# A streaming-encoder layer on eight cores: three more raw weight buffers, other rounding buffers, other places for roundings, and an MLP input transposed back in pieces

## The chip, the cores and the metric

The kernel runs on the eight cores of one Trainium2 chip. All cores run the same program; each computes its own 128 of the 1024 rows of the output and reads all weights from HBM for itself. The metric is the device time in microseconds (us) of the slowest core, as the median of several executions.

## The reference

One encoder layer in float32 with D = 1024, 1024 tokens, 256 memory tokens and an MLP four times as wide. Only the last two parts matter here:

```python
xn = rmsnorm(h); proj = xn @ w_in          # pool channels, q, k, v
h = h + (g_a * y_a + g_b * y_b) @ w_out    # pooling branch and differential attention, gated
# cross attention: 4 heads of 256, 256 memory tokens
cq = rmsnorm(h) @ w_cq;  ck, cv = rmsnorm(mem) @ w_ckv
o  = softmax(cq @ ck.T / 16) @ cv
h  = h + o @ w_co
# MLP
h  = h + square(relu(rmsnorm(h) @ w_ff1)) @ w_ff2
return rmsnorm(h)
```

## The kernel before

**Weights as units.** Every weight matrix is cut into units of 512 KB (128 partitions x 1024 float32). There are 170, numbered in the order in which TensorE (PE) uses them. The last are: 90 to 97 `cv`, 98 to 105 `co` (`w_co`), 106 to 137 `up` (`w_ff1`), 138 to 169 `down` (`w_ff2`). In `co` and in the first two halves of `up` the units go in the order of `PAIR`: (0,0) (0,1) (1,0) (1,1) (0,2) (0,3) (1,2) (1,3), where (i, j) is the output half i and the pair j of input tiles. So `up` (0,0) is 106, (0,1) 107, (1,0) 108, (1,1) 109, (0,2) 110.

**Four steps for each unit.** The queue of SyncE (SP) loads it into a raw buffer (`w_raw`, L700). ScalarE (ACT) rounds it to fp32r (`w_hi`, L1236; a rounding). VectorE (DVE) subtracts the rounding from the raw value (`w_lo`, L1594; a split). PE multiplies three times, hi by hi, lo by hi and hi by lo (L854 to L856), with two input tiles for each unit of 512 columns: six matmuls. A raw buffer is free for its next load when its unit is split. A buffer pair for hi and lo is free when PE has read its unit.

**Who sets the order.** `RAW_POOLS` and `SPLIT_POOLS` list which buffers exist for which units and after which step. `_slots` gives each unit the buffer that comes free first. On SP all loads stand in one queue in the order of units; one that waits for its buffer holds up all behind it. On ACT and DVE the roundings and splits stand between the other instructions, in an order written into the program: `high_for(step, ahead)` and `split_for(step, ahead)` emit those of all units that PE has needed by that step and `ahead` more (from `SPLIT_AHEAD`, and 2 more on ACT, where no number is given), and stop at a unit whose buffers come free only after that step. Engines take their instructions in order, so an instruction that waits holds up all behind it.

**Around the change.** The order on PE is: `cq`, `cv`, cross scores, transposes of the probabilities (`cross probs`), `cross out` 0, the rest of `cv`, transposes of `cross out` 0 (`cross cols` 0), `co` with `cross out` 1 and its transposes between. After `co` (1,2) PE transposes the first half of the residual h (`h mlp` 0), which DVE has just written (`add_to_h`, L1948). DVE multiplies the transposes by the gain into `scaled_t` (`scaled_columns`, L1908), ACT rounds that to `act_t_hi` (`scaled_high`, L1481), DVE makes `act_t_lo` (`scaled_low`, L1916), and `up` can begin. The second half (`h mlp` 1) is transposed after `up` (0,1), and `up` (0,2) is the first that needs it. Each half of `up` is followed by transposes of the previous one's squared ReLU (`ff`).

Of the kernel before, what the change touches and what calls it, by code (L numbers as in the profile page):

```python
# [24 lines left out]
F32 = mybir.dt.float32  # L25
F32R = mybir.dt.float32r
ALU = mybir.AluOpType
# [4 lines left out]
P = 128  # L32
# [9 lines left out]
CDH = D // CHEADS  # L42
# [326 lines left out]
def _slots(pools, free):  # L369
# [23 lines left out]
    (7, 1, FIRST["b", 1], END, ("heads", 1)),  # L393
    (8, 2, FIRST["ck", 3], END, ("merged", 1)),
    (10, 4, FIRST["b", 0], FIRST["cv", 0] + 4, ("attend", HEADS - 1)),
    (14, 4, FIRST["up", 0] + 2, END, ("cv", 1, 3)),
]
SPLIT_POOLS = [
    (0, 4, 0, END, None),
# [1 line left out]
    (13, 1, FIRST["q", 0], FIRST["k", 1], ("k", 0, 0, 1)),  # L401
    (14, 1, FIRST["q", 0], FIRST["k", 1], ("k", 0, 1, 1)),
    (4, 4, FIRST["b", 0] + 2, FIRST["up", 0] + 8, ("u", GROUPS - 1, 1)),
    (8, 2, FIRST["up", 0], END, ("cross scores", 1)),
    (10, 2, FIRST["up", 0], END, ("cross out", 1)),
]
RAW_SLOTS = 18


def _split_at(u):  # L410
# [19 lines left out]
def build(nc, t, out):  # L430
    ctx = ExitStack()
    with ctx:
# [118 lines left out]
        FLIP = keep("flip", [P, P])  # L551

        for start, count in ((offset_of["own_t"], 1), (offset_of["spare_0"], 2), (offset_of["attn_out"], 1),
                             (offset_of["gates"], 2), (64 * KB, 4), (32 * KB, 4)):
            for i in range(count):
                WR.append(at(f"w_raw_{len(WR)}", [P, KT * P], start + i * slot_bytes))

# [17 lines left out]
        def sem(name):  # L575
            return ctx.enter_context(nc.semaphore(name))
# [55 lines left out]
        pooled_lo = [sem(f"pooled_lo_{g}") for g in range(GROUPS)]  # L632
        mem_scaled = sem("mem_scaled")
        scaled_t = sem("scaled_t")
        merged = sem("merged")
        cross_neg = sem("cross_neg")
        ff_squared = sem("ff_squared")
# [8 lines left out]
        SQUARES += [("head", h) for h in range(MEM_AT, HEADS)]  # L646
        SQUARES += [(n, i) for n in ("h1", "h2", "h3") for i in range(3 if n == "h3" else 2)]
        SQUARED = {n: i + 1 for i, n in enumerate(SQUARES)}
        SCALED = {n: i + 1 for i, n in enumerate([(n, i) for n in ("mixed", "h cross", "h mlp") for i in range(2)])}

        def in_sbuf(*what):

# [3 lines left out]
        def tiles(ap):  # L656
            return ap.rearrange("p (k c) -> p k c", c=P)

        def high_taken(*what):

            bank, _, n = BANK[what]
            return bank_hi[bank], n + 1
# [177 lines left out]
        def _(pe):  # L840
# [135 lines left out]
            def half(name, i, a, ready=None, lo=0, hi=4):  # L976

                for j in range(lo, hi):
                    if ready and j % 2 == 0:
                        wait_taken(ready, j // 2)  # L980
                    linear((name, i), j, UNIT[(name, i), j], *a)

# [235 lines left out]
        def _(act):  # L1218
# [21 lines left out]
            def finished(*step, ahead=None):  # L1240
                if DONE[step] >= DONE["scores", HEADS - 1, 0]:
                    high_for(*step, ahead=ahead)
                act.wait_ge(tensor_done, DONE[step])
# [63 lines left out]
            def columns_high(dst, *what, scale=1.0):  # L1307
                finished(*what)
                signal_high(A(dst, PS[BANK[what][0]].rearrange("p (k c) -> p k c", c=P), ACT.Copy, scale=scale), *what)
# [164 lines left out]
            for i in range(2):  # L1474
                take(NAT[1][:, i * HALF:(i + 1) * HALF], "mix", i, step=("mix", i))

            def scaled_high(a, *what):
                high_for(*what)
                act.wait_ge(scaled_t, SCALED[what])
                i = what[1]  # L1480
                signal_high(A(AH[a][:, 4 * i:4 * i + 4, :], T32[:, i, :].rearrange("p (k c) -> p k c", c=P),  # L1481
                              ACT.Copy), *what)
# [24 lines left out]
            def cv_out(i):  # L1507
                finished("cv", i, 3)
                for m in range(2):
                    signal_high(A(CVH[:, m, i * HALF:(i + 1) * HALF], PS[BANK["cv", i, m][0]], ACT.Copy), "cv", i, m)  # L1510
# [14 lines left out]
            for i in range(2):  # L1525
                if i:
                    cv_out(1)
                finished("cross out", i)
                act.wait_ge(cross_recip, i + 1)
                bank = BANK["cross out", i][0]  # L1530
                for cl in range(2):
                    c = 2 * i + cl
                    ins = A(NAT[1][:, c * CDH:(c + 1) * CDH], PS[bank][:, cl * CDH:(cl + 1) * CDH], ACT.Copy,
                            scale=CRL[:, c:c + 1])
                ins.then_inc(bank_free[bank], 1)
                columns_high(AH[1][:, 4 * i:4 * i + 4, :], "cross cols", i)
            for i in range(2):
                h_square("h2", ("co",), C_H2, i)
                scaled_high(0, "h mlp", i)

            def ff_high(i):
                columns_high(FTH[:, 4 * i:4 * i + 4, :], "ff", i)
# [26 lines left out]
        def _(dve):  # L1569
# [11 lines left out]
            def split_for(*step, ahead=None):  # L1581


                nonlocal split
                needed = NEEDS[DONE[step] - 1]
                if ahead is None:
                    ahead = SPLIT_AHEAD.get(step[0], 2)
                while split < min(len(UNITS), needed + ahead):
                    slot, after = SPLIT[split]
                    if after > DONE[step]:  # L1590
                        break
                    by_act, count = high_count(split)
                    dve.wait_ge(w_hi_act if by_act else w_hi, count)
                    V.tensor_tensor(WL[slot][:], WR[RAW[split][0]][:], WH[slot][:].bitcast(F32),  # L1594
                                    ALU.subtract).then_inc(w_lo, 1)
                    split += 1
                assert split >= needed + min(ahead, 0), step
# [5 lines left out]
            def bank_of(*what):  # L1603
                return PS[BANK[what][0]]
# [298 lines left out]
            def scaled_columns(gain, *what):  # L1903

                i = what[1]
                finished(*what)
                scaled = tiles(T32[:, i, :])
                V.tensor_tensor(scaled, tiles(bank_of(*what)),  # L1908
                                CC[:, gain + 4 * i:gain + 4 * i + 4].unsqueeze(2).broadcast_to([P, 4, P]),
                                ALU.mult).then_inc(scaled_t, 1)  # L1910

            def scaled_low(a, *what):
                i = what[1]
                ks = slice(4 * i, 4 * i + 4)
                dve.wait_ge(*high_taken(*what))
                signal_free(V.tensor_tensor(AL[a][:, ks, :], tiles(T32[:, i, :]), AH[a][:, ks, :].bitcast(F32),  # L1916
                                            ALU.subtract), *what)
# [27 lines left out]
            def add_to_h(job, i, last):  # L1945
                c = slice(i * HALF, (i + 1) * HALF)
                finished(job, i, last)
                signal_free(V.tensor_tensor(H[:, c], bank_of(job, i), H[:, c], ALU.add), job, i)  # L1948
# [31 lines left out]
            for i in range(2):  # L1980
                ks = slice(4 * i, 4 * i + 4)
                columns_low(PTH[:, ks, :], PTL[:, ks, :], "cross probs", i)
            split_for("cv", 1, 3)
            for i in range(2):
                if i:
                    cv_splits(1)
                    split_for("co", 0, 1, ahead=5)
                ks = slice(4 * i, 4 * i + 4)
                columns_low(AH[1][:, ks, :], AL[1][:, ks, :], "cross cols", i)
            for i in range(2):  # L1990
                add_to_h("co", i, 3)
                scaled_columns(V_MLP, "h mlp", i)
                scaled_low(0, "h mlp", i)
            split_for("up", 1, 1)
            variance_of_h("h2", C_H2)

# [78 lines left out]
```

## Time and profile before

| | |
|---|---|
| median of 3 runs | 522.36 us (521.95 to 578.39) |
| profiled execution, its own time | 522.84 us |
| span of its slowest core (core 5) | 521.0 us; the eight cores 514.7 to 521.0 us |
| PE busy | 487.2 us (94%) |
| DVE busy | 368.0 us (71%) |
| ACT busy | 285.5 us (55%) |
| moved by DMA | 106.87 MB, mean 205 GB/s |

The profile is one execution, told for core 5 unless another is named. Times in the trace are counted from the start of that core's span. The profiled execution's own time is 1.8 us above its longest span. A busy PE is not PE at its peak: its matmuls overlap, and the time between the starts of two matmuls tells more than the length of one.

### The profile page before, as it was taken

The page shows a single profiled execution, that of the slowest core. Times are in us where ns is not written, and L with a number is a line of the kernel's source. Part 1 is how long each engine was busy: PE and PEld are TensorE (multiplying, and loading weights), DVE is VectorE, ACT ScalarE, POOL GpSimd, SP SyncE. Part 2 cuts the span into 40 slices and gives each one's busy share as a digit, 9 for nine tenths or more (in the row PEclk, how much of TensorE's full clock was granted, in tenths as well). Part 3 has the DMA queues.
Part 4 walks back from the last instruction along what each step waited for, and adds up shares of the span by engine and source line. Part 5 has one row for each costly group of instructions (what it writes and reads, how often), then busy time and mean ns, then how long its engine had stood idle before and what let it go on. Part 6 is the DMA issues. An engine that isn't in the chain of part 4 may idle for free.

```text
span 521.0 us, 7266 instructions; the slowest of 8 cores (514.7 to 521.0 us)
## 1 busy us (share of the span) xinstructions
PE 487.2 (94%) x2810; PEld 421.5 (81%) x2810; DVE 368.0 (71%) x463; ACT 285.5 (55%) x423; POOL 84.1 (16%) x64
## 2 busy tenths in 40 slices
PE   0799999999999999999999899999998999999894
PEld 0588878899888998789989797789887878887673
DVE  0789996783457525770189879989785589969694
ACT  1782353331233114842257698676685579987573
POOL 0203331351142512240141100000000010000010
PEclk9999999999999999999999999999999999999999
DMA  6993606542166415483089799999993999999981
GB/s 160 274 318 96 174 29 189 149 147 81 29 175 171 153 42 111 116 225 115 1 201 289 202 314 319 332 298 320 319 282 119 281 310 308 294 326 302 302 285 47
DMA packets 65347, 106.87 MB, mean 205 GB/s; under 512 B 3321, under 2 KB 25210, under 8 KB 65058
## 3 DMA queue, kind: packets, MB, share of 16 engines
q1 hardware_dynamic: 63874, 103.98, 68.4%
q10 hardware_dynamic: 1440, 2.45, 1.4%
q8 instruction: 22, 0.36, 0.3%
q14 instruction: 11, 0.09, 0.0%
HBM read 103.75 MB, written 2.66 MB: 204 GB/s over the span
## 4 chain that ended last, share of the span: by engine, by line
PE 59%; DVE 16%; DMA 8%; issue 6%; ACT 6%; SPq 2%; POOL 1%; POOLq 0%; ACTq 0%; DVEq 0%
PE bank L854 17%; PE bank L856 17%; PE bank L855 16%; DVE w_lo L1594 8%; DMA w_raw<-in_w_ff 6%; PE transpose_banks L879 3%; DMA w_raw<-in_w_in 2%; ACT w_hi L1236 2%; PE bank L940 2%; SPq L707 1%; PE score_banks L925 1%; PE score_banks L924 1%; DVE x_t_squared L1661 1%; DVE x_t_squared L1659 1%; ACT x_t_squared L1267 1%
## 5 line engine op out<-in xcount | busy, mean ns | idle before, releaser
L1594 DVE TENSOR_TENSOR w_lo<-w_raw,w_hi 128x1024 fp32r<-128x1024 f32 x170 | 206.9, 1254 | 27.9 <-POOL w_hi L783 14.0
L1236 ACT ACTIVATE w_hi<-w_raw 128x1024 fp32r<-128x1024 f32 x128 | 129.9, 1053 | 25.7 <-DMA w_raw<-in_w_ff 12.0
L854 PE MATMUL bank<-w_hi,x_t_hi 128*128 128x256 f32 (+1 forms) x288 | 86.8, 301 | 1.1 <-DVE w_lo L1594 1.1
L856 PE MATMUL bank<-w_hi,x_t_lo 128*128 128x256 f32 (+1 forms) x288 | 84.9, 295 | 0.0
L855 PE MATMUL bank<-w_lo,x_t_hi 128*128 128x256 f32 (+1 forms) x288 | 84.9, 295 | 0.0
L783 POOL TENSOR_SCALAR w_hi<-w_raw 128x1024 fp32r<-128x1024 f32 x38 | 47.4, 1256 | 129.3 <-PE bank L856 92.1
L854 PE MATMUL bank<-x_t_hi,w_hi 128*128 128x512 f32 x128 | 52.0, 406 | 16.7 <-DVE x_t_lo L1651 15.5
L854 PEld LDWEIGHTS bank<-w_hi,x_t_hi 128*128 128x128 f32 x288 | 55.1, 191 | 3.5 <-DVE w_lo L1594 1.3
L855 PEld LDWEIGHTS bank<-w_lo,x_t_hi 128*128 128x128 f32 x288 | 55.1, 191 | 1.6 <-issue 0.5
L856 PEld LDWEIGHTS bank<-w_hi,x_t_lo 128*128 128x128 f32 x288 | 55.1, 191 | 1.3
L1731 DVE CUSTOM_DVE_ANT_0 scores<-score_banks,bias_tile 128x1024 f32<-128x1024 f32 x16 | 19.6, 1225 | 51.0 <-PE score_banks L925 50.5
L855 PE MATMUL bank<-x_t_lo,w_hi 128*128 128x512 f32 x128 | 50.8, 397 | 0.0
L856 PE MATMUL bank<-x_t_hi,w_lo 128*128 128x512 f32 x128 | 50.7, 396 | 0.0
L854 PE MATMUL bank<-w_hi,act_t_hi 128*128 128x512 f32 (+1 forms) x120 | 47.4, 395 | 1.1 <-DVE act_t_lo L1916 0.8
L1298 ACT ACTIVATE values<-bank,rstd 128x256 f32<-128x256 f32 x32 | 13.3, 471 | 61.4 <-PE bank L856 60.8
L856 PE MATMUL bank<-w_hi,act_t_lo 128*128 128x512 f32 (+1 forms) x120 | 46.0, 383 | 0.0
L855 PE MATMUL bank<-w_lo,act_t_hi 128*128 128x512 f32 (+1 forms) x120 | 45.9, 383 | 0.0
L854 PEld LDWEIGHTS bank<-x_t_hi,w_hi 128*128 128x128 f32 x128 | 24.6, 192 | 22.8 <-DVE w_lo L1594 15.5
L1304 ACT ACTIVATE scores<-scores,neg_max 128x1024 f32<-128x1024 f32 x16 | 18.4, 1153 | 28.4 <-DVE neg_max L1731 28.4
L827 POOL TENSOR_TENSOR rstd<-variance,lambda_parts 128x1 f32<-128x1 f32 (+1 forms) x4 | 6.0, 1490 | 166.5 <-DVE variance L1628 150.8
L1286 ACT ACTIVATE keys_hi_lo<-bank 64x512 fp32r<-64x512 f32 x16 | 9.5, 591 | 39.8 <-DVE bank L1685 39.8
L856 PEld LDWEIGHTS bank<-x_t_hi,w_lo 128*128 128x128 f32 x128 | 24.6, 192 | 5.4
(213 smaller groups left out, 947.1 us busy)
## 6 DMA issues: line engine op xcount, KB each, us to landing
w_raw<-in_w_ff SPq DMA_DIRECT2D x64, 512.0 KB, 13.3
w_raw<-in_w_in SPq DMA_DIRECT2D x32, 512.0 KB, 10.6
w_raw<-in_w_gate SPq DMA_DIRECT2D x16, 512.0 KB, 11.2
w_raw<-in_w_ckv SPq DMA_DIRECT2D x16, 512.0 KB, 14.1
x_t<-in_x_keys_t SPq DMA_DIRECT2D x8, 512.0 KB, 12.6
bias_tile<-row_scratch SPq DMA_DIRECT2D x8, 512.0 KB, 6.0
w_raw<-in_w_b_proj SPq DMA_DIRECT2D x8, 512.0 KB, 12.6
w_raw<-in_w_a_proj SPq DMA_DIRECT2D x8, 512.0 KB, 13.0
```

Of the source, the lines that this page charges most:

```text
L783: nc.gpsimd.tensor_scalar(WH[slot][:], WR[RAW[u][0]][:], 1.0, 1.0, ALU.mult, ALU.mult).then_inc(w_hi, 1)
L854: mm(acc, ah, bh, start=start, stop=False)
L855: mm(acc, ah, bl, start=False, stop=False)
L856: return mm(acc, al, bh, start=False, stop=stop)
L879: ins = nc.tensor.transpose(bank[:, c:c + n], tile, IDN[0:n, 0:n])
L940: ins = mm(acc[:, 0:P], AT[:, i, :], VS[:, 2 * i + h % 2, :], start=(i == 0), stop=(i == ST - 1))
L1236: A(WH[slot][:], WR[RAW[high][0]][:], ACT.Copy).then_inc(w_hi_act, 1)
L1286: A(KS[0:DH, 0, r], PS[half][0:DH, :], ACT.Copy)
L1298: ins = A(VS[:, 2 * n:2 * n + 2, :], tiles(PS[BANK["v", pair, j][0]])[:, 2 * i:2 * i + 2, :], ACT.Copy, scale=RS[:, C_X + n:C_X + n + 1])
L1304: A(PM[:, m, :], PM[:, m, :], ACT.Exp, scale=-1.0, bias=NM[:, h % 2, m:m + 1], accum_out=LS[:, h, m:m + 1]).then_inc(exp_done, 1)
L1594: V.tensor_tensor(WL[slot][:], WR[RAW[split][0]][:], WH[slot][:].bitcast(F32), ALU.subtract).then_inc(w_lo, 1)
L1731: signal_free(V.tensor_tensor_reduce(out=PM[:, m, :], in0=SC[:, :], in1=BT[:], scale=-(DH ** -0.5), scalar=3e38, op0=ALU.add, op1=ALU.min, ...
```

## The change

It touches buffers and the order of instructions from the last `cv` units to the start of the MLP; what is computed stays.

- **Raw buffers.** Three more (`RAW_SLOTS` 21): number 18 lies where the cross probabilities lie and is free after their transposes; 19 and 20 lie on the transposed probabilities (hi and lo) and are free after `cross out` 1. Buffers 14 to 17, free after the last `cv` unit, are offered from `up` (2,1) on and no more from the third unit of `up`.
- **Buffers for hi and lo.** Pair 8 and 9 is offered from `co` (0,2) on, not from `up` (0,0).
- **Places of roundings and splits**, and the MLP's first half in two pieces of 256 columns.

What the planner's rule gives for the loads, worked out from the listing:

```
unit            waits, before             waits, after
106 to 109      splits of 96 to 99        the same
110             last cv unit on PE        cross probs transposed on PE
111 to 114      last cv unit (111 to 113) splits of 100 to 103
                split of 100 (114)
115 to 118      splits of 101 to 104      last cv unit on PE
119, 120        splits of 105, 106        cross out 1 on PE
121 to 126      splits of 107 to 112      splits of 104 to 109
127 and on      split of 14 earlier       split of 17 earlier
```

And for the units that each place emits:

```
ACT, at:        before            after
cross out 0     -                 102, 103 (ahead of reading cross out 0)
cross cols 0    -                 104, 105 (ahead of rounding cross cols 0)
cv 1            102 to 105        -
co 0 (square)   106, 107, 108     106, 107, 108
h mlp 0         109               -
co 1 (square)   110               109, 110
h mlp 1         111, 112          111, 112
DVE, at:        before            after
cv 1            100 to 103        100 to 102; then after cross cols 0: 103
co 0 (add)      105, 106          105, 106
h mlp 0         107               -
co 1 (add)      108               107, 108
h mlp 1         109, 110          109, 110
```

On DVE unit 104 stands after the split of cv's product in both. The core of the diff:

```diff
-    (14, 4, FIRST["up", 0] + 2, END, ("cv", 1, 3)),
+    (14, 4, FIRST["up", 2] + 1, END, ("cv", 1, 3)),
+    (18, 1, FIRST["up", 0] + 4, END, ("cross probs", 1)),
+    (19, 2, FIRST["up", 2] + 5, END, ("cross out", 1)),
...
-    (8, 2, FIRST["up", 0], END, ("cross scores", 1)),
+    (8, 2, FIRST["co", 0] + 4, END, ("cross scores", 1)),
...
             def half(name, i, a, ready=None, lo=0, hi=4):
-                    if ready and j % 2 == 0:
+                    if ready == "h mlp" and i == 0 and j == 0:
+                        pe.wait_ge(mlp_lo, 1)
+                    elif ready == "h mlp" and i == 0 and j == 1:
+                        wait_taken(ready, 0)
+                    elif ready and j % 2 == 0:
...
+            def mlp_high():                                     # ACT
+                high_for("h mlp", 0, ahead=0)
+                for p in range(2):
+                    act.wait_ge(scaled_t, SCALED["h mlp", 0] - 1 + p)
+                    ins = A(AH[0][:, 2 * p:2 * p + 2, :], T32[:, 0, p * CDH:(p + 1) * CDH]..., ACT.Copy)
+                    if p == 0:
+                        ins.then_inc(mlp_hi, 1)
+                signal_high(ins, "h mlp", 0)
...
+                    high_for("cross out", 0, ahead=8)
                 finished("cross out", i)
...
+                    high_for("cross cols", 0, ahead=9)
                 columns_high(AH[1][:, 4 * i:4 * i + 4, :], "cross cols", i)
...
-            split_for("cv", 1, 3)                               # DVE
+            split_for("cv", 1, 3, ahead=5)
...
-            for i in range(2):
-                add_to_h("co", i, 3)
-                scaled_columns(V_MLP, "h mlp", i)
-                scaled_low(0, "h mlp", i)
+            add_to_h("co", 0, 3)
+            split_for("h mlp", 0, ahead=0)
+            dve.wait_ge(tensor_done, DONE["h mlp", 0])
+            for p in range(2):
+                V.tensor_tensor(tiles(T32[:, 0, p * CDH:(p + 1) * CDH]), ..., ALU.mult).then_inc(scaled_t, 1)
+            dve.wait_ge(mlp_hi, 1)
+            V.tensor_tensor(AL[0][:, 0:2, :], ..., ALU.subtract).then_inc(mlp_lo, 1)
+            dve.wait_ge(*high_taken("h mlp", 0))
+            signal_free(V.tensor_tensor(AL[0][:, 2:4, :], ..., ALU.subtract), "h mlp", 0)
+            add_to_h("co", 1, 3)
+            scaled_columns(V_MLP, "h mlp", 1)
+            scaled_low(0, "h mlp", 1)
```

## Rows read from the trace of the kernel before

**Rows 1.** Page: busy tenths of the DMA engines, 40 slices of 13 us.

```profile
DMA  6993606542166415483089799999993999999981
```

**Rows 2.** Waits of PE, 380 to 521 us: total, times, longest.

```profile
PE bank L854 <- DVE w_lo L1594: 2.2, 3, 1.4
PE score_banks L854 <- DVE act_t_lo L1635: 1.9, 1, 1.9
PE bank L854 <- DVE act_t_lo L1916: 0.8, 1, 0.8
```

**Rows 3.** Busy time of the engines by stretches; last: granted clock, DMA share, GB/s.

```profile
392.00:397.00 5.00, 5.00 (x29) 4.39 (x28) 3.56 (x4) 1.45 (x4) 0.00 (x0) 1.00 0.60 224
397.00:402.00 5.00, 5.00 (x25) 3.83 (x23) 1.10 (x1) 2.68 (x4) 0.00 (x0) 1.00 0.01 3
402.00:406.00 4.00, 2.12 (x10) 1.75 (x10) 3.64 (x6) 2.68 (x4) 0.00 (x0) 1.00 0.62 141
...
485.00:500.00 15.00, 12.84 (x53) 9.35 (x53) 11.24 (x10) 9.88 (x11) 2.20 (x1) 1.00 1.01 307
```

**Rows 4.** Waits of SP's queue, 380 to 521 us.

```profile
SPq L700 <- PE bank L856: 15.1, 1, 15.1
```

**Rows 5.** SP's queue in order of time, 383 to 412 us: start, length, what.

```profile
383.16 3.77 SPq L700 DMA_DIRECT2D w_raw<-in_w_ff  x4
...
402.07 8.51 SPq L700 DMA_DIRECT2D w_raw<-in_w_ff  x9
```

**Rows 6.** ACT in order of time; in brackets: idle before, and what ended it.

```profile
396.13 0.84 ACT L1533 ACTIVATE natural<-bank,cross_recips 128x256 f32<-128x256 f32 x2 [3.52 <-PE bank L856]
...
399.82 3.88 ACT L1236 ACTIVATE w_hi<-w_raw 128x1024 fp32r<-128x1024 f32 x4
...
509.69 1.06 ACT L1236 ACTIVATE w_hi<-w_raw 128x1024 fp32r<-128x1024 f32 x1 [0.21 <-DMA w_raw<-in_w_ff]
```

**Rows 7.** DVE in order of time, 392 to 425 us.

```profile
393.36 2.35 DVE L1594 TENSOR_TENSOR w_lo<-w_raw,w_hi 128x1024 fp32r<-128x1024 f32 x2
400.90 2.36 DVE L1594 TENSOR_TENSOR w_lo<-w_raw,w_hi 128x1024 fp32r<-128x1024 f32 x2 [5.19 <-ACT w_hi L1236]
...
415.28 1.22 DVE L1594 TENSOR_TENSOR w_lo<-w_raw,w_hi 128x1024 fp32r<-128x1024 f32 x1
416.47 0.69 DVE L1908 TENSOR_TENSOR scaled_t<-transpose_banks,columns 128x512 f32<-128x512 f32 x1
...
420.21 2.35 DVE L1594 TENSOR_TENSOR w_lo<-w_raw,w_hi 128x1024 fp32r<-128x1024 f32 x2
...
423.86 0.69 DVE L1916 TENSOR_TENSOR act_t_lo<-scaled_t,act_t_hi 128x512 fp32r<-128x512 f32 x1 [0.70 <-ACT act_t_hi L1481]
```

**Rows 8.** PE in order of time, 403 to 514 us.

```profile
403.92 0.50 PE L854 MATMUL score_banks<-w_hi,act_t_hi 128*128 128x512 f32 x1 [1.88 <-DVE act_t_lo L1635]
...
415.84 0.60 PE L879 MATMUL transpose_banks<-columns,residual 128*128 128x128 f32 x4
...
418.61 0.50 PE L854 MATMUL bank<-w_hi,act_t_hi 128*128 128x512 f32 x1 [0.78 <-DVE act_t_lo L1916]
...
424.70 0.41 PE L854 MATMUL bank<-w_hi,act_t_hi 128*128 128x512 f32 x1
...
466.06 0.48 PE L854 MATMUL bank<-w_hi,ff_t_hi 128*128 128x512 f32 x1
...
513.57 0.39 PE L855 MATMUL bank<-w_lo,ff_t_hi 128*128 128x512 f32 x1
513.80 0.39 PE L856 MATMUL bank<-w_hi,ff_t_lo 128*128 128x512 f32 x1
```

**Rows 9.** Groups by line and shape: busy, mean ns, idle before.

```profile
L2017 DVE TENSOR_TENSOR residual<-bank,residual 128x256 f32<-128x256 f32 x2 | 0.8, 420 | 2.2 <-PE bank L856 2.2
...
L1252 ACT ACTIVATE h_squared<-residual 128x256 f32<-128x256 f32 x2 | 0.8, 416 | 4.0 <-DVE residual L2017 3.9
```

**Rows 10.** Core 3, one stretch; columns as in the third group.

```profile
404.00:408.00 4.00, 4.00 (x13) 3.10 (x12) 2.25 (x3) 0.28 (x1) 0.00 (x0) 0.57 0.98 255
```

More of the change, by code:

```diff
@@ L403 @@
     (4, 4, FIRST["b", 0] + 2, FIRST["up", 0] + 8, ("u", GROUPS - 1, 1)),
-    (8, 2, FIRST["up", 0], END, ("cross scores", 1)),
+    (8, 2, FIRST["co", 0] + 4, END, ("cross scores", 1)),
     (10, 2, FIRST["up", 0], END, ("cross out", 1)),
 ]
-RAW_SLOTS = 18
+RAW_SLOTS = 21
 def _split_at(u):
@@ L553, in build @@
         for start, count in ((offset_of["own_t"], 1), (offset_of["spare_0"], 2), (offset_of["attn_out"], 1),
-                             (offset_of["gates"], 2), (64 * KB, 4), (32 * KB, 4)):
+                             (offset_of["gates"], 2), (64 * KB, 4), (32 * KB, 4), (104 * KB, 1), (114 * KB, 2)):
             for i in range(count):
@@ L634, in build @@
         scaled_t = sem("scaled_t")
+        mlp_hi = sem("mlp_hi")
+        mlp_lo = sem("mlp_lo")
         merged = sem("merged")
@@ L648, in build @@
         SQUARED = {n: i + 1 for i, n in enumerate(SQUARES)}
-        SCALED = {n: i + 1 for i, n in enumerate([(n, i) for n in ("mixed", "h cross", "h mlp") for i in range(2)])}
+        SCALED = {n: i + 1 for i, n in enumerate([(n, i) for n in ("mixed", "h cross") for i in range(2)])}
+        SCALED["h mlp", 0] = SCALED["h cross", 1] + 2
+        SCALED["h mlp", 1] = SCALED["h cross", 1] + 3
         def in_sbuf(*what):
@@ L1475, in _ @@
                 take(NAT[1][:, i * HALF:(i + 1) * HALF], "mix", i, step=("mix", i))
+            def mlp_high():
+                high_for("h mlp", 0, ahead=0)
+                for p in range(2):
+                    act.wait_ge(scaled_t, SCALED["h mlp", 0] - 1 + p)
+                    ins = A(AH[0][:, 2 * p:2 * p + 2, :], T32[:, 0, p * CDH:(p + 1) * CDH].rearrange("p (k c) -> p k c", c=P),
+                            ACT.Copy)
+                    if p == 0:
+                        ins.then_inc(mlp_hi, 1)
+                signal_high(ins, "h mlp", 0)
             def scaled_high(a, *what):
@@ L1527, in _ @@
                     cv_out(1)
+                else:
+                    high_for("cross out", 0, ahead=8)
                 finished("cross out", i)
@@ L1535, in _ @@
                 ins.then_inc(bank_free[bank], 1)
+                if i == 0:
+                    high_for("cross cols", 0, ahead=9)
                 columns_high(AH[1][:, 4 * i:4 * i + 4, :], "cross cols", i)
@@ L1538, in _ @@
                 h_square("h2", ("co",), C_H2, i)
-                scaled_high(0, "h mlp", i)
+                if i == 0:
+                    mlp_high()
+                else:
+                    scaled_high(0, "h mlp", 1)
             def ff_high(i):
@@ L1989, in _ @@
                 columns_low(AH[1][:, ks, :], AL[1][:, ks, :], "cross cols", i)
-            for i in range(2):
-                add_to_h("co", i, 3)
-                scaled_columns(V_MLP, "h mlp", i)
-                scaled_low(0, "h mlp", i)
+            add_to_h("co", 0, 3)
+            split_for("h mlp", 0, ahead=0)
+            dve.wait_ge(tensor_done, DONE["h mlp", 0])
+            for p in range(2):
+                V.tensor_tensor(tiles(T32[:, 0, p * CDH:(p + 1) * CDH]), tiles(bank_of("h mlp", 0)[:, p * CDH:(p + 1) * CDH]),
+                                CC[:, V_MLP + 2 * p:V_MLP + 2 * p + 2].unsqueeze(2).broadcast_to([P, 2, P]),
+                                ALU.mult).then_inc(scaled_t, 1)
+            dve.wait_ge(mlp_hi, 1)
+            V.tensor_tensor(AL[0][:, 0:2, :], tiles(T32[:, 0, 0:CDH]), AH[0][:, 0:2, :].bitcast(F32),
+                            ALU.subtract).then_inc(mlp_lo, 1)
+            dve.wait_ge(*high_taken("h mlp", 0))
+            signal_free(V.tensor_tensor(AL[0][:, 2:4, :], tiles(T32[:, 0, CDH:]), AH[0][:, 2:4, :].bitcast(F32),
+                                        ALU.subtract), "h mlp", 0)
+            add_to_h("co", 1, 3)
+            scaled_columns(V_MLP, "h mlp", 1)
+            scaled_low(0, "h mlp", 1)
             split_for("up", 1, 1)
```

## The prediction

> **What bounds the kernel now.** I read the page's slices first. From slice 29 on (365 us) PE is nearly full, and so are the DMA engines, with one dent at 390 to 404 us [rows 1]. The waits of PE from 380 us on then say what is left to win: 4.9 us in five waits, two of them once each for the columns of `cross cols` and `h mlp`, three for splits of weights [rows 2]. So PE sets the end of this part, and only what moves its stream forward counts. The idle time of ACT or DVE counts nothing by itself.
>
> Three places matter; each has its cause on another engine.
>
> *The dent.* DMA moves 224 GB/s in 392 to 397 us, nothing in the next five and little until 406 [rows 3]. SP had issued units 106 to 109 by 387 us and the next nine from 402.07 on [rows 5]; between, its queue waits 15.1 us for PE [rows 4]. That is unit 110, whose buffer is free after the last `cv` unit. Idle DMA time: 0.40 x 5 + 0.99 x 5 + 0.38 x 4 = 8.5 us.
>
> *The start of `co`.* PE waits 1.88 us for `act_t_lo` [rows 2, 8]. That stands on DVE behind the splits of 102 and 103, for which DVE had been waiting 5.19 us [rows 7]. ACT did their roundings only at 399.82, four in a row without a wait for a load, though it had been idle for 3.52 us before it read `cross out` 0 [rows 6].
>
> *The tail.* In 485 to 500 us DMA is full at 307 GB/s and PE busy for 12.84 of 15 us [rows 3]. A unit of 524 KB takes 1.71 us at that rate. PE needs six matmuls 0.23 us apart [rows 8], 1.37 us. ACT still waits for a load at the last rounding, at 509.69 [rows 6]. The last 32 units are bound by loads, and the dent at 400 is paid for there.
>
> **The change part by part.**
>
> *A. Roundings 102 to 105 earlier.* They go into ACT's idle time: two at `cross out` 0 beginning near 392.6, two after its reading ends near 397.0. Four in a row took 3.88 us [rows 6], so a pair takes 2.0 and is done by 394.7, ahead of the 396.13 at which PE's result arrived, and by 399.1, where the transposes end. The cover needs the loads: about 1.1 MB (two units) still came after 392 us [rows 3] and these are the last of 98 to 109, that is 108 and 109, so 102 to 105 had landed. Of DVE's splits only 102 is left ahead of `act_t_lo`, and it is done by 397. PE has its matmuls of the last `cv` unit until 401.9, and `act_t_lo` is ready near 400.6. The wait goes: -2.0 us (1.88 and the longer first matmul). What is late next is `cross out` 1, which needs `cv_lo`. Now the split of 103 stands ahead of that and fits into the wait for PE. Bounds: 0 to -2.1.
>
> *B. First MLP half in pieces.* Before, PE's transposes end at 416.44 and `up` begins at 418.61 [rows 8]: 2.17 us for three instructions of 512 columns. A 256-column one takes 0.42 us on either engine [rows 9], so a third of each pair is cut: 3 x 0.42 and three hand-overs of 0.06 make 1.45. `up` begins 0.7 us earlier after the transposes. The wait for the second piece is covered by (0,0) on PE.
>
> The row of the 512-column piece on DVE is 0.69 us [rows 7], against 2 x 0.42 for two halves [rows 9], so pieces cost DVE 0.15 a pair. The Trainium skill, "VectorE: DVE Perf Modes", section "The TRN2 errata — SBUF-src ops pay a fixed extra latency per instruction", advises tiles of 512 elements or more, since each small tile pays the bubble anew. By that rule alone the two DVE pairs would make this part 0.3 us slower; by the rows the path is 0.7 shorter, since the first piece is handed on early.
>
> *C. Splits moved behind the first half.* Before, the split of 107 ran at 415.28 and was over when the transposes came [rows 7]: it cost nothing. Now 107 and 108 stand behind both pieces and ahead of the residual of the second half, and 109, 110 behind that as before. DVE's chain from the end of the transposes T: pieces, with the wait for ACT, to T + 1.85; two splits 2.35; the residual 0.65; two splits 2.35; scaling 0.65; ACT 0.7; `act_t_lo` 0.69. Sum T + 9.25 for `up` (0,2). Before it was 424.70 - 416.44 = T + 8.26 [rows 8]. So B and C together cost +1.0: what the pieces win at `up` (0,0), PE gives back as short waits ahead of (0,1), ahead of the second transposes, and some 1.2 us ahead of (0,2). If the splits overlap better than I add them, B keeps its 0.7. Bounds: -0.7 to +1.2. I take +1.0, since rows 7 have each term at its length. Behind the waiting DVE instruction (for `mlp_hi`) stand exactly these splits, and SP waits for them with loads 124 to 126. It loses nothing by that, since those are then more than ten units ahead of PE.
>
> On ACT 109 and 110 move behind the pieces. Their splits come 3 us later: covered.
>
> *D. Loads into the dent.* Unit 110 waits only for the transposes of the probabilities, near 391.6; 111 to 113 for the splits of 100 to 102, at 394.6, 395.8 and, by A, 397. Four units of 1.71 us fill 6.8 us of the 8.5. Unit 114 waits for 103 until 402, with four units behind it that were bound to that time anyway. 119 and 120 follow at 406. Until the end the loads run some 7 us ahead, less about 1 us where they wait for buffers near 417 us (124 on, for the splits in C). The last rounding would be possible near 503.5, while PE wants it near 506. PE then sets the end of `down` alone. Its unhindered length: from 424.70 to 466.06 are 28 units and 7 groups of transposes, 41.36 us [rows 8]. At 1.37 for a unit that leaves 0.43 for a group. `down` is 32 x 1.37 + 0.43 = 44.3, against 466.06 to 514.03 (the last start and 0.23) = 48.0. So D gives -3.7. Bounds: 0 (another limit of the loads) to -3.7. I take -3.6, nearly all of it, since about 2 us are in hand.
>
> The row of the tail, 307 GB/s with all cores loading [rows 3], makes a unit 1.71 us. The Trainium skill, "HBM Reference", section "Specifications (TRN2)", gives each core of a pair about 358 GB/s when both stream. By an estimate from that page a unit would take 1.46 us, next to PE's 1.37; the dent would then be worth little and D near 0, which is the first rival below.
>
> *Around it.* RAW and hi/lo pools change nothing for units below 102, and what lies behind PE's last matmul (some 7 us) stays. SP issues the same loads, DVE two pairs more by halves, ACT one.
>
> **Sum.** A -2.0, B and C +1.0, D -3.6: -4.6 us on core 5. On core 3 (span 520.0) the idle time of 2 us was followed by 4 us at a granted clock of 0.57 [rows 10], that is mostly at 1.2 instead of 2.4 GHz. That costs some 1.7 us more, which go with the wait. So no core should stay behind. Against the profiled execution's own 522.84 that makes 518.2; that execution lay 0.5 above the median, so I forecast **518.0 us** on the median's scale.
>
> **The rivals.**
>
> *Loads not the limit (first rival).* The dent is filled, but the tail's stalls stay: the rate falls since all cores take more at once, or SP's new waits (103, then 107 on) open another dent. Against it: ten units are then in the buffers instead of five, and rows 3 show a full DMA only from 406 on. Then only A, B and C are left: -1.0, 521.4 us.
>
> *The moved splits cost nothing (second).* C overlaps with PE's own work, and pieces keep their gain: -2.0 - 0.7 - 3.7 = -6.4, 516.0 us. For it: DVE is idle before T. Against it: each of the four splits is 1.2 us of a chain without slack.
>
> *The clock (third, slower).* The change turns one wait of 2 us into three short ones within 7 us, at `up` (0,1), at the second transposes and at (0,2). Core 3 shows that the clock can fall behind such a wait [rows 10]; core 5 shows that it need not. If it fell after each, for as long as there, it would cost 3 x 1.7 = 5.1 us: -4.6 + 5.1 = +0.5, 522.9 us, slower than before. It decides from three falls on; one fall leaves 519.7. Against it: each wait is shorter than the one on core 3.
>
> That the change does not do what it says I see only for the third buffer group: 19 and 20 come free at 406, after the dent.
>
> **How the numbers follow.** Forecast 0.60 (516.8 to 519.8), first rival 0.14, second 0.13, third 0.07; 0.06 for what I don't see. The range takes in the second rival and the first, with the bounds of B and C: 515.5 to 521.9. Two per cent, 10.4 us, is about what a measurement of this kernel can tell from no change. All cases named lie within it: 0.93. Faster by more would need more than all waits of PE from 380 us on: 0.03. Slower by more: 0.04, from what I don't see.
>
> **What would show it.** A: `co` begins right behind `cv`, with no wait over 0.3 us, near 401.9. B: `up` (0,0) within 1.5 us of the end of the transposes. C: PE waits ahead of (0,2) for `act_t_lo`, about 1 us, and starts it near 423.7. D: DMA busy from 392 to 402 us, no wait of ACT for a load behind 470 us, no wait of PE for a split there, and PE's last matmul near 509.5. The prediction is wrong if the tail's waits for splits stay, if DMA has another dent near 415 to 425 us that reaches PE, or if the granted clock falls in the start of `up`.

## The result

| | before | after |
|---|---|---|
| median of 4 runs | 522.74 us | 518.49 us (518.28 to 518.95) |
| ratio, 95% interval | | 0.9927 [0.9915, 0.9939] |
| profiled execution, its own time | 522.84 us | 518.95 us |
| span of its slowest core | 521.0 us (core 5) | 517.1 us (core 6) |
| spans of the eight cores | 514.7 to 521.0 us | 512.7 to 517.1 us |

The change is worth 0.7%; that is under 2%, but its interval is well clear of 1. One of before's four executions (578.39 us) and the profiled one of experiment 1 ran in the chip's slower state; the ratios leave such executions out, and without it before's median is 522.36 us. The profile after is told for its slowest core, core 6.

Since the slowest core differs, the two traces are best laid over each other at one event. I take the start of PE's first matmul of `cross out` 0 and call it X. From there I measured stages of PE's stream on every core, as starts of matmuls in PE's timeline; the last matmul is counted to 0.23 us behind its start. The first column of numbers is core 5 of before, on which the prediction was worked out; the others are medians over the eight cores.

```
us                                 before,   before,   after,
                                   core 5    8 cores   8 cores
X to co                             9.42      9.42      7.38
co to the transposes of h mlp 0    11.92     11.92     11.78   (13.49 on cores 3, 6, 7 of before)
transposes to up (0,0)              2.77      2.77      2.02
up (0,0) to the second transposes   2.88      2.88      3.21
second transposes to up (0,2)       3.21      3.21      4.26
up (0,2) to down                   41.36     41.36     41.47
down to its last matmul            47.97     46.15     44.28   (before: 44.26 to 47.97)
X to the last matmul              119.53    118.33    114.41   (after: 114.37 to 114.44)
last matmul to the end of the span  7.01      7.03      6.97
X itself, from the span's start   394.50    394.25    393.26   (after: 391.34 to 395.74)
```

After the change every core needs the same 114.4 us from X on. What still separates the cores is X, that is work ahead of the change: core 6 is the slowest because its X is the latest.

The DMA slices of the page, as in [rows 1]. The dent behind slice 29 is no longer empty (slice 30 is a 9, 31 an 8).

```profile
DMA  7995517451165513384059699999989799999961
```

Waits of PE from 380 to 521 us on core 6 (total, times, longest). Of five waits in [rows 2] one is left, for the `act_t_lo` of the second MLP half.

```profile
PE bank L860 <- DVE act_t_lo L1944: 0.8, 1, 0.8
```

The stretches of [rows 3] on core 6, in the same columns. DMA moves 296 GB/s where it moved 3, and PE is never without work in 402 to 406 us. A smaller dent is left there (share 0.35). In the tail DMA has a share of 0.93 here and of 0.53 to 0.83 on the other cores, and PE is full.

```profile
392.00:397.00 5.00, 5.00 (x33) 4.43 (x32) 3.77 (x6) 3.37 (x6) 0.00 (x0) 1.00 0.92 282
397.00:402.00 5.00, 5.00 (x27) 4.15 (x27) 1.89 (x3) 3.33 (x5) 0.00 (x0) 1.00 0.91 296
402.00:406.00 4.00, 4.00 (x20) 3.34 (x19) 3.07 (x4) 1.09 (x2) 0.00 (x0) 1.00 0.35 75
485.00:500.00 15.00, 15.00 (x68) 12.43 (x67) 14.62 (x13) 12.00 (x13) 3.35 (x1) 1.00 0.93 325
```

Waits of SP's queue for PE in the same part, against 15.1 us in [rows 4]: 5.0 us for the transposes of the probabilities (unit 110) and 1.5 us for a later one. The queue also waits for splits, before as after. The third line is for 398 to 405 us alone: its longest wait, 4.5 us, is that of unit 114 for the split of 103, and it makes the smaller dent.

```profile
SPq L706 <- PE transpose_banks L885: 5.0, 1, 5.0
SPq L706 <- PE bank L862: 1.5, 1, 1.5
SPq L706 <- DVE w_lo L1622: 5.3, 2, 4.5
```

ACT in order of time (as [rows 6]): two roundings ahead of the reading of `cross out` 0 and two behind it, then `act_t_hi`. The last row is the last rounding of the kernel, 6.6 us earlier than in [rows 6] (7.8 us earlier counted from X).

```profile
393.73 2.01 ACT L1246 ACTIVATE w_hi<-w_raw 128x1024 fp32r<-128x1024 f32 x2
...
397.37 0.84 ACT L1556 ACTIVATE natural<-bank,cross_recips 128x256 f32<-128x256 f32 x2 [1.63 <-PE bank L862]
398.10 2.00 ACT L1246 ACTIVATE w_hi<-w_raw 128x1024 fp32r<-128x1024 f32 x2
400.56 0.60 ACT L1319 ACTIVATE act_t_hi<-transpose_banks 128x512 fp32r<-128x512 f32 x1 [0.46 <-PE transpose_banks L885]
...
503.10 1.06 ACT L1246 ACTIVATE w_hi<-w_raw 128x1024 fp32r<-128x1024 f32 x1 [0.21 <-DMA w_raw<-in_w_ff]
```

DVE in order of time (as [rows 7]). First `act_t_lo` of `cross cols` 0, which no split holds up any more. Then the two pieces, the moved splits of 107 and 108, the residual of the second half, the splits of 109 and 110, the scaling, and the `act_t_lo` for which PE waits.

```profile
401.19 0.69 DVE L1663 TENSOR_TENSOR act_t_lo<-transpose_banks,act_t_hi 128x512 fp32r<-128x512 f32 x1 [3.11 <-ACT act_t_hi L1319]
...
415.54 0.76 DVE L2022 TENSOR_TENSOR scaled_t<-transpose_banks,columns 128x256 f32<-128x256 f32 x2 [1.11 <-PE transpose_banks L885]
416.44 0.43 DVE L2026 TENSOR_TENSOR act_t_lo<-scaled_t,act_t_hi 128x256 fp32r<-128x256 f32 x1 [0.15 <-ACT act_t_hi L1492]
416.79 0.42 DVE L2029 TENSOR_TENSOR act_t_lo<-scaled_t,act_t_hi 128x256 fp32r<-128x256 f32 x1
417.12 2.35 DVE L1622 TENSOR_TENSOR w_lo<-w_raw,w_hi 128x1024 fp32r<-128x1024 f32 x2
419.39 0.68 DVE L1976 TENSOR_TENSOR residual<-score_banks,residual 128x512 f32<-128x512 f32 x1
419.99 2.35 DVE L1622 TENSOR_TENSOR w_lo<-w_raw,w_hi 128x1024 fp32r<-128x1024 f32 x2
422.26 0.68 DVE L1936 TENSOR_TENSOR scaled_t<-transpose_banks,columns 128x512 f32<-128x512 f32 x1
423.64 0.69 DVE L1944 TENSOR_TENSOR act_t_lo<-scaled_t,act_t_hi 128x512 fp32r<-128x512 f32 x1 [0.70 <-ACT act_t_hi L1502]
```

PE in order of time (as [rows 8]): the last matmul of `cv` and the first of `co` 0.23 us behind it, the first transposes, `up` (0,0), the second transposes, `up` (0,2), and the last matmul.

```profile
402.89 0.39 PE L862 MATMUL bank<-w_hi,mem_t_lo 128*128 128x512 f32 x1
403.12 0.39 PE L860 MATMUL score_banks<-w_hi,act_t_hi 128*128 128x512 f32 x1
...
414.90 0.60 PE L885 MATMUL transpose_banks<-columns,residual 128*128 128x128 f32 x4
...
416.92 0.50 PE L860 MATMUL bank<-w_hi,act_t_hi 128*128 128x512 f32 x1
...
420.13 0.66 PE L885 MATMUL transpose_banks<-columns,residual 128*128 128x128 f32 x4
...
424.39 0.50 PE L860 MATMUL bank<-w_hi,act_t_hi 128*128 128x512 f32 x1 [0.84 <-DVE act_t_lo L1944]
...
509.92 0.39 PE L862 MATMUL bank<-w_hi,ff_t_lo 128*128 128x512 f32 x1
```

### The profile page after: what moved, and what is told of

It reads as the page before. It is cut to its first block, busy times and chain, and to the rows that moved or that the text cites. A ratio compares the mean times of both kernels' runs of the same rounds, so it can differ in the third digit from the quotient of the medians.

```text
span 517.1 us, 7270 instructions; the slowest of 8 cores (512.7 to 517.1 us)
## 1 busy us (share of the span) xinstructions
PE 486.4 (94%) x2810; PEld 421.5 (82%) x2810; DVE 367.8 (71%) x465; ACT 283.8 (55%) x424; POOL 86.6 (17%) x64
## 4 chain that ended last, share of the span: by engine, by line
PE 64%; DVE 19%; issue 6%; ACT 4%; DMA 2%; SPq 2%; POOL 2%; POOLq 0%; DVEq 0%; ACTq 0%
PE bank L860 18%; PE bank L862 18%; PE bank L861 18%; DVE w_lo L1622 11%; PE transpose_banks L885 3%; DMA w_raw<-in_w_in 2%; SPq L713 2%; PE bank L946 1%; PE score_banks L931 1%; PE score_banks L930 1%; PE score_banks L860 1%; DVE x_t_squared L1687 1%; ACT x_t_squared L1277 1%; PE score_banks L862 1%; PE score_banks L861 1%
## 5 line engine op out<-in xcount | busy, mean ns | idle before, releaser
L1246 ACT ACTIVATE w_hi<-w_raw 128x1024 fp32r<-128x1024 f32 x128 | 127.9, 1051 | 18.5 <-PE bank L862 6.3
L860 PE MATMUL bank<-x_t_hi,w_hi 128*128 128x512 f32 x128 | 51.9, 406 | 18.3 <-DVE x_t_lo L1679 16.5
L860 PEld LDWEIGHTS bank<-w_hi,act_t_hi 128*128 128x128 f32 x120 | 22.5, 188 | 8.2 <-issue 1.7
```

The lines of the kernel that those rows point to most:

```text
L860: mm(acc, ah, bh, start=start, stop=False)
L1246: A(WH[slot][:], WR[RAW[high][0]][:], ACT.Copy).then_inc(w_hi_act, 1)
```

## The experiments

They ran on four chips, on which the kernel before takes about 526 us. So each is told by its ratio to the kernel before on the same chip, with its 95% interval, and by the stages above. "Whole" is X to the last matmul. Before has 118.33 (median), after 114.41.

**1. The loads alone.** The kernel before with the new raw buffers, and nothing else.

```diff
-    (14, 4, FIRST["up", 0] + 2, END, ("cv", 1, 3)),
+    (14, 4, FIRST["up", 2] + 1, END, ("cv", 1, 3)),
+    (18, 1, FIRST["up", 0] + 4, END, ("cross probs", 1)),
+    (19, 2, FIRST["up", 2] + 5, END, ("cross out", 1)),
...
-RAW_SLOTS = 18
+RAW_SLOTS = 21
```

> The kernel before with the raw buffers of the change alone (21, and the new places of 14 to 20); roundings, splits and MLP columns as before. Measured by the time from PE's first matmul of cross out 0 to its last matmul, median of the cores: 118.3 us before, 114.4 after. Theory (the tail is bound by loads, and filling the dent cures it by itself): the wait of 2.0 us ahead of co stays, the tail's waits go although unit 113 now loads only at 402 us; 24 units of down take 44.3 us on every core instead of 44.3 to 48.0, the whole 115.9 us (117.5 where the clock falls behind the wait); device time near 520.3 us. Rival (the loads run ahead only because the early roundings free their buffers): waits of 1.5 us or more stay in the tail of the slowest cores, over 117 us, near 521.5 us.

Ratio 0.994 [0.9916, 0.9964]. `Down` is 44.25 to 44.29 us on seven cores, the same as with the whole change, and 44.57 on core 7. X to `co` stays at 9.42. So the loads alone take away the tail's stalls, but for 0.3 us on one core. Waits of PE on core 2: none for a split is left, and the one ahead of `co` is still there. The second row, in the columns of [rows 3], is the same core behind that wait: the granted clock is 0.57. It falls on five of the eight cores, and these need 13.5 us for the next stage instead of 11.9. (Cores 0 and 1, which come to X some 17 us late in this profile, are two of the five.) The whole is 115.9 to 116.1 us on the three others and 117.4 on these five.

```profile
PE score_banks L856 <- DVE act_t_lo L1637: 1.9, 1, 1.9
```

```profile
404.00:408.00 4.00, 4.00 (x11) 3.17 (x12) 2.42 (x3) 0.70 (x2) 0.00 (x0) 0.57 0.82 189
```

**2. The roundings alone.** The kernel before with the other hi and lo buffers and the new places of roundings and splits of 102 to 105, without new raw buffers and without pieces.

```diff
-    (8, 2, FIRST["up", 0], END, ("cross scores", 1)),
+    (8, 2, FIRST["co", 0] + 4, END, ("cross scores", 1)),
...
+                else:
+                    high_for("cross out", 0, ahead=8)
...
+                if i == 0:
+                    high_for("cross cols", 0, ahead=9)
...
-            split_for("cv", 1, 3)
+            split_for("cv", 1, 3, ahead=5)
```

> The kernel before with the roundings and splits of units 102 to 105 at their new places and the buffer pair 8 and 9 from co (0,2) on; raw buffers and MLP columns as before. Theory (where loads bind the end, what PE wins ahead is waited for later): the wait ahead of co is gone on every core (7.4 us from cross out 0 to co instead of 9.4), but down takes 2 us longer on the cores where loads bind, so the whole stays at 118 to 119 us there and falls by 2 us only on the others; device time within 0.7 us of before. Rival (each part counts by itself): all cores 2.0 us shorter, 116.3 us median, 520.5 us.

Ratio 1.0015 [0.9994, 1.0036]: no difference. X to `co` is 7.38 on every core, so 2.04 us are won there. They don't reach the end: `down` grows to 47.2 to 51.9 us (median 49.73), the whole to 119.17. Being 2 us earlier at `co` doesn't bring the loads earlier, so PE waits for them in the tail. The whole is even longer than before, by 0.8 us in the median. Core 5 shows one reason: its two waits for splits are longer than those of [rows 2], and behind the longest, 4.2 us, the granted clock falls to 0.50, for which I had no term. The windows have the columns of [rows 3]; the first row is the dent, as empty as before.

```profile
PE bank L854 <- DVE w_lo L1598: 4.9, 2, 4.2
```

```profile
397.00:402.00 5.00, 5.00 (x29) 4.24 (x28) 1.71 (x3) 3.33 (x5) 0.00 (x0) 1.00 0.02 9
472.00:476.00 4.00, 0.48 (x1) 0.49 (x2) 2.36 (x3) 3.97 (x6) 0.00 (x0) 0.71 0.94 289
476.00:480.00 4.00, 4.00 (x13) 3.12 (x13) 1.77 (x3) 1.11 (x3) 0.00 (x0) 0.50 0.98 323
```

**3. Three more buffers, but the first one free late.** The kernel after, with buffer 18 released by the last `cv` unit, as 14 to 17 are. All other waits of SP's queue stay behind that one.

```diff
-    (18, 1, FIRST["up", 0] + 4, END, ("cross probs", 1)),
+    (18, 1, FIRST["up", 0] + 4, END, ("cv", 1, 3)),
```

> The changed kernel with one edit: raw buffer 18 is given out only after the last cv unit, so that unit 110 and all loads behind it start at 402 us as before, with 21 buffers. Theory (what counts is the dent, not the number of buffers): the tail's waits come back; from cross out 0 to the last matmul about 117 to 118 us on the cores where loads bind, device time 521 to 522 us. Rival (17 buffers in the MLP instead of 14 give the lead): no waits in the tail, 114.4 us, 518.5 us.

Ratio 1.0031 [1.0004, 1.0059], a little slower than before. The buffers are as many as in the kernel after; the start of the part is that of after, stage by stage; `down` is 45.7 to 52.45 us (median 49.20) and the whole 119.33. So it isn't the number of buffers that counts but the time at which the queue gets past unit 110. Waits of PE on core 7 and its dent:

```profile
PE bank L860 <- DVE w_lo L1622: 4.8, 4, 2.4
```

```profile
397.00:402.00 5.00, 5.00 (x29) 4.37 (x28) 3.73 (x4) 3.30 (x6) 0.00 (x0) 1.00 0.28 107
402.00:406.00 4.00, 4.00 (x22) 3.27 (x21) 1.82 (x2) 1.53 (x2) 0.00 (x0) 1.00 0.02 4
```

**4. Without the pieces and the moved splits.** The kernel after, with the start of the MLP as in the kernel before (half 0 in one piece, splits 107 to 110 and rounding 109 in their old places).

```diff
-            add_to_h("co", 0, 3)
-            split_for("h mlp", 0, ahead=0)
-            ...
+            for i in range(2):
+                add_to_h("co", i, 3)
+                scaled_columns(V_MLP, "h mlp", i)
+                scaled_low(0, "h mlp", i)
```

> The changed kernel with the MLP's first half in one piece again and the splits of 107 to 110 and the rounding of 109 at their places of before; loads and roundings of 102 to 105 stay. Theory (the moved splits cost more than the pieces win): up (0,0) begins 2.8 us after the transposes instead of 2.0, but (0,2) comes 0.6 us earlier: 113.8 us instead of 114.4 from cross out 0 to the last matmul, device time near 517.9 us. Rival (the pieces pay): 115.1 us, 519.2 us.

Ratio 0.9892 [0.9852, 0.9932]. The three stages from the first transposes are 2.77, 2.88 and 3.21 again, and the whole is 113.67: 0.74 us less than after. So B and C together cost time, as forecast. (Rounding 109 goes back with them, so it is part of this sum.)

**5. Pieces with the splits in another order.** The kernel after, with 107 ahead of the transposes, where it was before; the residual of the second half right behind the pieces; 108 and 109 behind that; 110 between the scaling and `act_t_lo`. On ACT 109 is rounded with 106 to 108, and 112 behind the rounding of the second half.

```diff
-            split_for("h mlp", 0, ahead=0)
+            split_for("h mlp", 0, ahead=3)
...
-            add_to_h("co", 1, 3)
-            scaled_columns(V_MLP, "h mlp", 1)
-            scaled_low(0, "h mlp", 1)
+            (the residual of the second half)
+            split_for("h mlp", 1, ahead=2)
+            (the scaling of the second half)
+            split_for("h mlp", 1, ahead=3)
+            scaled_low(0, "h mlp", 1)
```

> The changed kernel with the pieces, but the split of 107 ahead of the transposes of the first MLP half (as before the change), the residual of the second half right behind the pieces, 108 and 109 behind that, 110 between the scaling and act_t_lo of the second half; on ACT 109 with 106 to 108, and 112 behind the second half's rounding. Theory (DVE's order, not its amount of work, makes the three waits): up (0,2) comes 7.5 us after the start of the first transposes instead of 9.5, with no wait over 0.3 us; 112.4 us from cross out 0 to the last matmul, device time near 516.5 us. Rival (DVE is full there, or the loads bind again): 113.5 us or more, 517.6 to 518.5 us.

Ratio 0.9862 [0.9827, 0.9898]. The stages are 2.02, 2.87 and 3.21: the gain of the pieces with none of their cost. The whole is 112.90 in the median; two cores have a longer `down` (44.91 and 44.43) and 113.56 and 113.08. The 112.4 that I expected was added up wrongly: it counted 7.5 us to `up` (0,2) from the end of the transposes, though stages are counted from their start. From the start 2.02 + 2.87 + 3.21 = 8.10 is what PE needs without a wait.

**6. The same order without pieces.** Experiment 5 with half 0 in one piece (`mlp_high` out, `scaled_columns` and `scaled_low` for half 0 in).

> The order of the previous kernel, but the first half in one piece. Theory: up (0,0) comes 0.7 us later after the transposes than with pieces and nothing gives it back, so 113.1 us from cross out 0 to the last matmul, device time near 517.2 us, 0.7 more than with pieces. Rival (pieces gain nothing, since act_t_lo of the second half comes at the same time): the same as with pieces, 112.4 us.

Ratio 0.9861 [0.9842, 0.988], on the same chip as experiment 5. The whole is 113.66 against 112.90: the pieces are worth 0.76 us, all of it at `up` (0,0) (2.77 against 2.02). The ratios can't tell this; the traces show it on every core.

The Trainium skill, "VectorE: DVE Perf Modes", section "The TRN2 errata — SBUF-src ops pay a fixed extra latency per instruction", advises 512 elements or more in an instruction, since each small one pays the bubble anew. A fixed cost is seen in the rows after: the pair of `scaled_t` takes 0.76 us against 0.69 for one of 512 columns, 0.07 more and not the 0.15 that I had priced. For DVE's busy time the rule holds; for this path the measurement decides against it, since PE begins after the first piece.

**7. Without buffers 19 and 20.** The kernel after with `RAW_SLOTS` 19.

```diff
-    (19, 2, FIRST["up", 2] + 5, END, ("cross out", 1)),
```

> The changed kernel with 19 raw buffers: 19 and 20 are left out. Theory (the four loads in the dent count, the two late buffers do not): loads end 1.5 us later, which the 3 to 5 us in hand cover; 114.4 us from cross out 0 to the last matmul, 518.5 us. Rival (the number of buffers counts): waits for splits in the tail of some cores, over 115 us, 519.5 us.

Ratio 0.9894 [0.9853, 0.9935]. The whole is 114.43 in the median; two cores have a longer `down` (44.90 and 44.60). Those two buffers count for at most 0.6 us on single cores. What the raw buffers bring, they bring through number 18 and the order of the rest.

**8 and 9. The kernel after and the order of experiment 5, once more on one chip.** No new edits.

> The changed kernel as it is, beside the next one on the same chip. Theory: 114.4 us from cross out 0 to the last matmul on every core, ratio to the kernel before 0.990 to 0.993. Rival: on another chip the tail's waits come back on some cores.

> The reordered kernel (with pieces) once more, beside the changed kernel on the same chip. Theory: 112.9 us from cross out 0 to the last matmul, 1.5 us under the changed kernel, ratio to the kernel before lower by 0.003. Rival: the gain goes with a longer start on the slowest core or with waits for loads, and the ratios are the same.

Ratios 0.9898 [0.9863, 0.9932] and 0.9892 [0.9864, 0.9919]: no difference in time. The trace tells why. The kernel after has 114.35 to 114.44 on every core. The new order has 112.88 to 112.92 on the four cores whose X is at 394.1 or earlier, but 113.4 to 114.6 on the four whose X is at 395.9 or later, and these set the time. On such a core PE, 1.5 us earlier, has again caught up with the loads. Being late is not all of it: in experiment 5 the latest core, with X at 398.2, lost nothing, and the two that lost had X at 395.1 and 396.5. Waits of PE on core 7, and its stretches as in [rows 3]:

```profile
PE bank L860 <- DVE w_lo L1622: 0.9, 1, 0.9
```

```profile
402.00:406.00 4.00, 4.00 (x19) 3.32 (x18) 3.07 (x5) 1.09 (x2) 0.00 (x0) 1.00 0.48 182
485.00:500.00 15.00, 14.98 (x66) 11.77 (x65) 12.29 (x12) 10.26 (x12) 2.23 (x1) 1.00 1.01 350
```

**10. The new order, with the rest of the dent filled.** Unit 114 waits for the split of 103. That split moves, with 104, into DVE's idle time ahead of `act_t_lo` of `cross cols` 0 (3.11 us in the rows of DVE above).

```diff
-            split_for("cv", 1, 3, ahead=5)
+            split_for("cv", 1, 3, ahead=7)
```

> The reordered kernel, and DVE splits 103 and 104 in its idle time ahead of act_t_lo of cross cols 0 instead of behind it, so that the load of 114 starts near 400 us, not 403. Theory (on cores that come late to cross out 0 the reordered kernel was bound by loads again, 0.5 to 1.7 us in down): a fifth unit fills what was left of the dent, down takes 44.3 to 44.6 us on every core, 112.9 us from cross out 0 to the last matmul, ratio to the kernel before 0.985 to 0.988. Rival (the rate of the loads is what all cores together get, and late cores get the rest): down stays over 45 us on the latest cores, ratio 0.989.

Ratio 0.9836 [0.9803, 0.9869], the lowest of the study, though its interval overlaps those of experiments 4 to 9. The whole is 112.87 to 112.96 on every core, late ones too (core 0, X at 396.01). On core 0 none of PE's waits for a weight or for the MLP's columns is left; the only one (0.5 us in two) lies ahead of X. The dent at 402 to 406 us is filled to 0.73, against 0.35 on core 6 of after:

```profile
PE transpose_banks L885 <- ACT cross_probs L1541: 0.5, 2, 0.3
```

```profile
397.00:402.00 5.00, 5.00 (x28) 4.21 (x27) 4.07 (x5) 3.33 (x5) 0.00 (x0) 1.00 0.93 302
402.00:406.00 4.00, 4.00 (x19) 3.29 (x18) 1.44 (x3) 1.09 (x2) 0.00 (x0) 1.00 0.73 189
```

It ran on another chip than experiments 8 and 9. That it is faster than the kernel after rests on the traces (1.5 us less from X on). The lead of the loads is thin: on core 4 one unit of the tail landed only 2.5 us before PE used it, and rounding and split take 2.3.

## Why the prediction was right, and where its terms were off

**A, the wait ahead of `co`: -2.0 forecast, -2.04 measured**, on every core. `act_t_lo` was to be ready 6.1 us behind X (400.6 on core 5); it was after 6.14 (401.88 on core 6). The next stage is 0.14 shorter too, nearly all of it in its first twelve matmuls (2.72 us against 2.85); that makes 2.18, a little over my bound of 2.1. One reading was off: not two units but five, 105 to 109, landed behind 392 us on core 5 (392.25 to 397.43). The conclusion held, since 102 to 105 were there in time. On the three cores of before whose clock fell, another 1.6 us went with the wait (13.49 to 11.78 less the 0.14 that the others won too); I had 1.7. After the change the clock falls on no core in the start of `up`, so the third rival, falls behind the new short waits, didn't come.

**B, the pieces: as forecast.** From the start of the transposes to `up` (0,0) the terms gave 0.60 + 1.45 = 2.05 us; it was 2.02. Experiments 5 and 6 show the gain alone, 0.76.

**C, the moved splits: right in kind, too large.** PE gives back 0.33 us up to the second transposes, at (0,1) and ahead of them, and 1.05 ahead of (0,2), where it waits 0.84 us for `act_t_lo` and not 1.2. B and C together cost 0.63 by the stages (-0.75 + 0.33 + 1.05) and 0.74 by experiment 4, where I had 1.0. The chain on DVE from the end of the transposes was 8.89 us (415.50 to 424.39) and not 9.25: the pieces were out of the way after 1.62 and not 1.85, and the steps behind them follow each other up to 0.08 closer than the sum of their lengths. Experiment 5 shows that it is the order and not the amount of work: with the residual ahead of the splits, and two roundings moved on ACT, all of this goes.

**D, the loads: the size was right, one term on the way and one sign were not.** `Down` came out at 44.28, where I had 44.3, and on core 5 that is -3.69, where I had -3.6. Experiment 1 gets the same 44.3 from the loads alone, and experiments 2 and 3 show that it goes when the dent stays. But I took 6.8 of 8.5 us of the dent as filled. On core 6 the idle DMA time is 0.08 x 5 + 0.09 x 5 + 0.65 x 4 = 3.5 us, so only 5.0 were filled. The lead that I drew from it, some 7 us and 1 less later, came all the same: unit 114 landed at 407.6 us (core 6) and not 415.3 (core 5 of before), the last unit at 503.1 and not 509.7. The share is not the whole story: in 406 to 412 us a full DMA moved 245 GB/s on core 5 of before and 291 on core 6 of after. It was enough: between landing plus 2.3 us (rounding and split) and PE's use, every unit of the tail has 2.9 us in hand or more on core 6, where that is least. The wrong sign: ACT still waits for loads at nearly every rounding of the tail (6.1 us in 15 waits behind 470 us); this doesn't reach PE. And on cores whose `down` had been 44.26 already (6 and 7 of before), D is worth nothing.

**The sum.** -4.6 was forecast for core 5; from X on it became 5.1 us shorter there (119.53 to 114.44). The span of the slowest core fell by 3.9 only, and the median by as much (522.36 to 518.49). The difference is X: it is 1.24 us later on core 6 of after than on core 5 of before. I had worked on one core and let its time stand for the slowest of eight. So that the total came as close as it did (518.0 against 518.49) was luck in part: too high a cost in C and too small a gain in A hid part of the later X. The addition was off too. 522.36 less 4.6 is 517.8, 0.2 under the 518.0 that I wrote, and the slip went the right way. What sets X on a core, the runs here don't show; it was 389.7 to 400.0 us in the profiles, two cores of experiment 1 aside, whatever the kernel.

Of the rivals, "loads not the limit" falls with experiment 1, and "the moved splits cost nothing" with experiment 4. It was right that the costs of C could be had back, but by another order (experiment 5), and on all cores only with more load ahead of it (experiments 9 and 10). I had also written that two per cent is about what a measurement of this kernel can tell; the interval here is 0.24% wide, and 0.7% stood clear of it.

## What to carry to other kernels

When the last stage is bound by loads in one in-order queue, look for the last stretch in which that queue stood idle, and free one buffer earlier there: the first unit that waits holds up all others, and the number of buffers behind it hardly mattered here. A wait removed ahead of such a stage is waited for again at its end (experiments 2 and 9), so make the load lead and the gain together. On an engine with a chain that others wait for, put what the next engine needs first, and the work for later units behind it; and measure stages from an event that all cores share before saying what the slowest one gains.

## What the runs showed of the hardware

- The clock falls behind a wait on some cores and not on others. Behind the 1.9 us ahead of `co` it fell on three of eight cores of before and on five of eight in experiment 1 (granted 0.57 over 4 us on core 2, about 1.6 us lost), and behind 4.2 us on core 5 of experiment 2 (0.50). Behind the 0.8 us of after it fell on none. Which cores it takes, nothing here explains.
- What a full DMA moves in the tail is not one number. In 485 to 500 us of before, with all eight cores at a share of 0.96 or more, it is 301 to 329 GB/s; in experiment 2, at 0.97 or more, 306 to 321. In experiment 5, where four cores are at 0.60 or less, core 7, at 1.03, moves 368, but cores 3 and 4, nearly as full, move 327 and 340. That the load of the other cores is the cause is not shown. The Trainium skill, "HBM Reference", section "Specifications (TRN2)", gives about 358 for each core when both of a pair stream. With all eight streaming the measurement lies under that; on core 5 of before it was 307, and there the loads bound the tail.
- Edits worth a few tenths of a microsecond show in the stages of a trace, to 0.05 us on eight cores at once. The intervals of the ratios are 0.2 to 0.8% wide, 1.3 to 4.3 us.
